# Encoder layer with experts: sines and cosines copied by VectorE, and the output projection's inputs loaded and prepared during attention

**Trace summary.** One profiled execution on the slowest core, in us unless ns is written; L12 is line 12 of the kernel. 1 busy time (PEld: TensorE's weight loads), 2 busy tenths in 40 slices (PEclk: granted clock), 3 DMA queues, 4 the chain that ended last, 5 costly groups with the idle time before them and its releaser, 6 DMA issues.

```text
span 2249.7 us, 29028 instructions; the slowest of 8 cores (2209.9 to 2249.7 us)
## 1 busy us (share of the span) xinstructions
PE 1610.0 (72%) x10720; PEld 958.2 (43%) x10720; DVE 606.5 (27%) x1586; ACT 712.1 (32%) x976; POOL 300.1 (13%) x245
## 2 busy tenths in 40 slices
PE   3899617888888119972398977978779687796840
PEld 2443203334444004562276654645546464464520
DVE  4633304521111018836122111111111111110128
ACT  5523304479998105430021111111111011111123
POOL 0200000000000007650011010110101101010015
PEclk9997658778888559755699776777778677777765
DMA  8999999999998973329699999999999999999936
GB/s 214 114 128 110 114 141 109 110 130 112 109 109 98 109 149 104 117 95 223 137 209 226 199 200 193 208 218 200 199 197 211 214 199 196 194 204 220 166 108 235
DMA packets 66313, 367.20 MB, mean 163 GB/s; under 512 B 8448, under 2 KB 10880, under 8 KB 52864
## 3 DMA queue, kind: packets, MB, share of 16 engines
q0 software_dynamic: 40112, 232.07, 71.5%
q1 hardware_dynamic: 26064, 133.28, 18.6%
HBM read 532.38 MB, written 116.72 MB: 289 GB/s over the span
## 4 chain that ended last, share of the span: by engine, by line
PE 59%; another core or an unknown queue 11%; ACT 9%; DVE 8%; DMA 6%; issue 5%; SPq 1%; DVEq 0%; POOL 0%; ACTq 0%; POOLq 0%
PE ps L657 13%; PE ps L659 12%; PE ps L673 12%; ACT ptb L810 6%; PE ps L445 4%; PE ps L533 3%; PE ps L574 2%; PE ps L546 2%; DMA cosT<-rsc 2%; DMA xg<-h_rows,idxi 2%; PE ps L595 2%; DMA xt<-x 1%; PE ps L471 1%; PE ps L421 1%
## 5 line engine op out<-in xcount | busy, mean ns | idle before, releaser
L657 PE MATMUL ps<-xgT,wch 128*128 128x256 bf16 x2048 | 329.6, 316 | 145.7 <-DMA wch<-w_exp 143.7
L864 ACT ACTIVATE sa<-ps 128x256 f32<-128x256 f32 x256 | 98.3, 384 | 858.2 <-PE ps L659 858.1
L1216 DVE TENSOR_TENSOR actT<-ps,sa 128x256 bf16<-128x256 f32 x256 | 108.6, 424 | 875.2 <-ACT sa L864 872.9
L673 PE MATMUL ps<-wch,actT 128*128 128x512 bf16 x1024 | 313.6, 440 | 38.4 <-DMA wch<-w_exp 38.4
L657 PEld LDWEIGHTS ps<-xgT,wch 128*128 128x128 bf16 x2048 | 227.1, 112 | 260.5 <-issue 210.3
L659 PE MATMUL ps<-xgT,wch 128*128 128x256 bf16 x2048 | 324.2, 312 | 0.0
L810 ACT ACTIVATE ptb<-ps 128x1536 bf16<-128x1536 f32 x171 | 244.8, 1448 | 24.7 <-PE ps L533 20.5
L659 PEld LDWEIGHTS ps<-xgT,wch 128*128 128x128 bf16 x2048 | 228.6, 112 | 52.0
L673 PEld LDWEIGHTS ps<-wch,actT 128*128 128x128 bf16 x1024 | 110.6, 109 | 137.5 <-issue 117.8
L533 PE MATMUL ps<-qT,kT 96*128 96x512 bf16 x512 | 163.5, 436 | 1.0 <-DVEq L360 1.0
L546 PEld LDWEIGHTS ps<-vaug,ptb 128*128 128x128 bf16 x2048 | 81.3, 102 | 130.7 <-issue 130.0
(11 more groups left out here) (218 smaller groups left out, 1738.0 us busy)
## 6 DMA issues: line engine op xcount, KB each, us to landing
wch<-w_exp POOLq DMA_DIRECT2D x40, 2048.0 KB, 73.3
w_early<-w_exp POOLq DMA_DIRECT2D x24, 3072.0 KB, 286.2
wch<-w_early SPq DMA_DIRECT2D x24, 3072.0 KB, 25.4
wch<-w_exp POOLq DMA_DIRECT2D x40, 1024.0 KB, 80.9
xt<-x SPq DMA_DIRECT2D x16, 512.0 KB, 8.9
xe<-x SPq DMA_DIRECT2D x16, 512.0 KB, 5.3
moe_acc<-r SPq DMA_DIRECT2D x16, 512.0 KB, 3.8
rt<-moe_acc SPq DMA_DIRECT2D x16, 512.0 KB, 4.1
```

The lines of the kernel that those rows point to most:

```text
L657: pe.matmul(gb[:, 0:CAP], lhsT=T.wgate(sl, k, j), rhs=T.xgT[e_ % 2][:, k, :], start=(k == 0), stop=(k == 7))
L673: i_ = pe.matmul(T.pst[ct][:, dh * 512:(dh + 1) * 512], lhsT=T.actT[ft % 4][:, ct * 128:(ct + 1) * 128], rhs=T.wdown(sl, j, dh), start=(ft ...
L864: act.activation(out=T.sa[ft % 2][:], in_=bank(4 + ft % 2)[:, 0:CAP], func=AF.Silu).then_inc(s["m_sa"], 1)
L1216: dve.tensor_tensor(out=T.actT[ft % 4][:], in0=bank(4 + ft % 2)[:, CAP:2 * CAP], in1=T.sa[ft % 2][:], op=ALU.mult).then_inc(s["m_act"], 1)
```

**Timings so far.**

- median of 3 runs: 2237.06 us
- profiled execution: 2250.71 us, span of its slowest core 2249.7 us
- spans of the 8 cores: 2209.9 to 2249.7 us
- TensorE busy: 1610.0 us (72%)
- ScalarE busy: 712.1 us (32%)
- VectorE busy: 606.5 us (27%)
- GpSimd busy: 300.1 us (13%)
- GpSimd's DMA queue: 232.07 MB, 71.5% of the 16 engines' span
- SyncE's and other hardware queues: 133.28 MB, 18.6%

**Computes.**

```python
# per core: x (2048, 1024) float32; one layer
h = layer_norm(x, emb_ln_g, emb_ln_b)
proj = h @ w_in                         # 384 q latents, 256 kv latents, 32 rope key, 2*512 conv
attn = mla_attention(proj[..., :384], proj[..., 384:640], proj[..., 640:672], positions, ...)
#   8 heads of 64+32 (rope) columns, value 64; rope multiplies by
#   cos and sin of position * inv_freq; full softmax over 2048 keys
conv = conformer_conv(proj[..., 672:], ...)     # GLU, depthwise width 31, LayerNorm, silu
mix = concat([attn, conv]) @ w_o                # output projection
h = layer_norm(ALPHA * h + mix, ln1_g, ln1_b)
moe = expert_choice_moe(h, w_router, w_gate, w_up, w_down)  # 16 experts, 256 tokens each
h = layer_norm(ALPHA * h + moe, ln2_g, ln2_b)
```

**Modification.** The full-width tables `cosT` and `sinT` and their 32 transfers go. VectorE copies the rows of one block to four groups of partitions, into two buffers each, at the head of each block's latents. The loads of stage 5's tables and its first 7 tiles of x are issued after the load of `wo`, during attention, into memory that is free from then on, and VectorE prepares the tables after the 25th of 32 attention groups.

```diff
-        self.cosT = al("cosT", [128, S], F32)
-        self.sinT = al("sinT", [128, S], F32)
+        self.cosb = [al("cosb", [128, 512], F32) for _ in range(2)]
+        self.sinb = [al("sinb", [128, 512], F32) for _ in range(2)]
...
# wr, wrg, g0e, b0e, g1, b1, g1pk, b1pk, bh, bl, blf and the 7 buffers xe
# are allocated before attn_tok instead of after attnT
...
 # dve_program, stage 2
-    dve.wait_ge(s["trig_dma"], 16 * 32)
+    dve.wait_ge(s["act_sin"], 2)
     def latents(b):
+        for j in range(4):
+            dve.tensor_copy(out=T.sinb[pb][32 * j:32 * (j + 1), :], in_=T.rsc[0][32 * b:32 * (b + 1), :]).then_inc(s["c_trig"], 1)
+            dve.tensor_copy(out=T.cosb[pb][32 * j:32 * (j + 1), :], in_=T.rsc[1][32 * b:32 * (b + 1), :]).then_inc(s["c_trig"], 1)
         for j in range(5):
...
+        dve.wait_ge(s["c_trig"], 8 * (b + 1))
-        dve.tensor_tensor(out=T.t1[64:96, :], in0=bank(4 + f % 4)[64:96, :], in1=T.cosT[64:96, bs], op=ALU.mult)
+        dve.tensor_tensor(out=T.t1[64:96, :], in0=bank(4 + f % 4)[64:96, :], in1=T.cosb[pb][64:96, :], op=ALU.mult)
...
 # dve_program, stage 3
+    def prepare():      # the same instructions that stood at the head of stage 5
+        dve.wait_ge(s["ld_e"], 16 * 7)
+        ...
     for g in range(H * 4):
...
+        if g == 24:
+            prepare()
...
 # sp_program
-    sp.wait_ge(s["act_sin"], 2)
-    for blk in range(4):
-        for i, dst in enumerate((T.sinT, T.cosT)):
-            for j in range(4):
-                sp.dma_start(out=dst[32 * j:32 * (j + 1), blk * 512:(blk + 1) * 512], in_=T.rsc[i][blk * 32:(blk + 1) * 32, :]).then_inc(s["trig_dma"], 16)
-    sp.wait_ge(s["trig_dma"], 16 * 32)
     stage_end(sp, s, 2)
     sp.wait_ge(s["cv_wo"], 16)
     sp.dma_start(out=T.wo[:], ...)
-    stage_end(sp, s, 3)
-    stage_end(sp, s, 4)
     # loads of wr, g0e, b0e, g1, b1, g1pk, b1pk (ld_e)
+    for t in range(NRX):
+        sp.dma_start(out=T.xe[t % NRX][:], in_=X.x[t * 128:(t + 1) * 128, :]).then_inc(s["e_xt%d" % (t % NRX)], 16)
+    stage_end(sp, s, 3)
+    stage_end(sp, s, 4)
     for it in range(NT + 8):
         t = it
-        if t < NT:
-            if t >= NRX:
-                sp.wait_ge(s["e_z"], 2 * (t - NRX + 1))
+        if NRX <= t < NT:
+            sp.wait_ge(s["e_z"], 2 * (t - NRX + 1))
             sp.dma_start(out=T.xe[t % NRX][:], ...)
```

More of the change, by code:

```diff
@@ L232, in __init__ @@
         ar.release(self.hT, self.wl, self.cqb, self.ckvb, *self.cqn, *self.ckvn, *self.sqq, self.rq, self.rk, self.t1, self.t2, *self.rot)
-        ar.release(*self.rsc, self.cosT, self.sinT, self.Wqn, self.Wqr, self.Wqs, self.Wk2, self.Wv)
+        ar.release(*self.rsc, *self.cosb, *self.sinb, self.Wqn, self.Wqr, self.Wqs, self.Wk2, self.Wv)
         ar.flush()
         self.wo = al("wo", [128, 8, D], BF16)
+        self.wr = al("wr", [128, 8, E], F32)
+        self.wrg = al("wrg", [128, 8, E], F32)
+        self.g0e = al("g0e", [128, D], F32)
+        self.b0e = al("b0e", [128, D], F32)
+        self.g1 = al("g1", [128, D], F32)
+        self.b1 = al("b1", [128, D], F32)
+        self.g1pk = al("g1pk", [128, 8], F32)
+        self.b1pk = al("b1pk", [128, 8], F32)
+        self.bh = al("bh", [1, D], BF16)
+        self.bl = al("bl", [1, D], BF16)
+        self.blf = al("blf", [1, D], F32)
+        self.xe = [al("xe", [128, D], F32) for _ in range(NRX)]
         self.attn_tok = al("attn_tok", [128, NT, 512], BF16)
@@ L246, in __init__ @@
         self.h1b = [al("h1b", [128, D], BF16) for _ in range(NRS)]
[L247 to L254, removed]
         self.brow = al("brow", [1, E], F32)
         self.aff = al("aff", [128, NT, E], F32)
[L257 to L260, removed]
         self.zt = [al("zt", [128, D], F32) for _ in range(NRZ)]
@@ L333 @@
     "bar cv_early cv_wl cv_wo "
-    "ld_ident ld_const ld_qkv ld_trig ld_cw ld_g0 pool_const dve_w dve_trig act_sin trig_dma dg "
+    "ld_ident ld_const ld_qkv ld_trig ld_cw ld_g0 pool_const dve_w dve_trig act_sin c_trig dg "
     "a_mv a_rs a_nm a_xn a_xg a_tr a_hT ld_g2 z_o "
@@ L1039, in latents @@
         dve.wait_ge(s["c_fill"], f + 1)
-        dve.tensor_tensor(out=T.t1[64:96, :], in0=bank(4 + f % 4)[64:96, :], in1=T.cosT[64:96, bs], op=ALU.mult).then_inc(s["c_t"], 1)
-        dve.tensor_tensor(out=T.t2[64:96, :], in0=bank(4 + f % 4)[96:128, :], in1=T.sinT[96:128, bs], op=ALU.mult).then_inc(s["c_outd"], 1)
+        dve.wait_ge(s["c_trig"], 8 * (b + 1))
+        dve.tensor_tensor(out=T.t1[64:96, :], in0=bank(4 + f % 4)[64:96, :], in1=T.cosb[pb][64:96, :], op=ALU.mult).then_inc(s["c_t"], 1)
+        dve.tensor_tensor(out=T.t2[64:96, :], in0=bank(4 + f % 4)[96:128, :], in1=T.sinb[pb][96:128, :], op=ALU.mult).then_inc(s["c_outd"], 1)
         dve.wait_ge(s["c_outd"], emptied(f)[1])
@@ L1056, in heads @@
             if kind == "x":
-                dve.tensor_tensor(out=T.t1[:], in0=out, in1=T.cosT[:, bs], op=ALU.mult).then_inc(s["c_outd"], 1)
+                dve.tensor_tensor(out=T.t1[:], in0=out, in1=T.cosb[b % 2][:], op=ALU.mult).then_inc(s["c_outd"], 1)
             elif kind == "s":
-                dve.tensor_tensor(out=T.t2[:], in0=out, in1=T.sinT[:, bs], op=ALU.mult).then_inc(s["c_outd"], 1)
+                dve.tensor_tensor(out=T.t2[:], in0=out, in1=T.sinb[b % 2][:], op=ALU.mult).then_inc(s["c_outd"], 1)
                 dve.wait_ge(s["c_outd"], emptied(f)[1])
@@ L1074, in dve_program @@
     stage_end(dve, s, 2)
+    def prepare():
+        dve.wait_ge(s["ld_e"], 16 * 7)
+        c = Count(s["e_prep"])
+        dve.tensor_scalar(out=T.g0e[:], in0=T.g0e[:], scalar1=ALPHA, scalar2=None, op0=ALU.mult).then_inc(c.up(), 1)
+        dve.tensor_scalar(out=T.b0e[:], in0=T.b0e[:], scalar1=ALPHA, scalar2=None, op0=ALU.mult).then_inc(c.up(), 1)
+        dve.wait_ge(c.sem, 2)
+        dve.tensor_copy(out=T.bh[:], in_=T.b0e[0:1, :]).then_inc(s["e_bh"], 1)
+        dve.wait_ge(s["e_bh"], 1)
+        dve.tensor_tensor(out=T.blf[:], in0=T.b0e[0:1, :], in1=T.bh[:], op=ALU.subtract).then_inc(s["e_bh"], 1)
+        dve.wait_ge(s["e_bh"], 2)
+        dve.tensor_copy(out=T.bl[:], in_=T.blf[:]).then_inc(s["e_bh"], 1)
+        dve.tensor_scalar(out=T.g1[:], in0=T.g1[:], scalar1=ALPHA, scalar2=None, op0=ALU.mult).then_inc(c.up(), 1)
+        dve.tensor_scalar(out=T.b1[:], in0=T.b1[:], scalar1=ALPHA, scalar2=None, op0=ALU.mult).then_inc(c.up(), 1)
+        for k in range(8):
+            dve.tensor_scalar(out=T.wrg[:, k, :], in0=T.wr[:, k, :], scalar1=T.g1pk[:, k:k + 1], scalar2=None, op0=ALU.mult).then_inc(s["e_wrg"], 1)
     for g in range(H * 4):
```

**Predicted.** The whole core was taken to wait for transfers in two places: 46 + 87 = 133 us won, 54 given back beside the conversion, leaving 79; 2237 - 79 = 2158 us, 8 times in 10 between 2115 and 2195.

**After the run.** New time over old: 0.9711, so faster.

The change took the kernel from a median of 2241.38 us (2233.56 to 2250.41, 4 runs) to 2177.53 us (2163.6 to 2189.31, 4 runs): ratio 0.9711, 95% interval 0.9629 to 0.9794, 64 us less at the medians. The profiled execution has a span of 2162.6 us on its slowest core, 0. The granted clock differed between executions and dies: after the change the two executions with 0.82 to 0.84 on all cores took 2163.6 and 2168.0 us and the two with 0.75 to 0.80 on one die or both 2187.1 and 2189.3, and in the profile before it was 0.75 on the die of the slowest core, 5; so stages are compared on core 0, whose mean clock was 0.818 and 0.820 in the two profiles.

The account below looks back on a forecast made before the run.

Parts of the forecast that it names:

- The first wait and the copies: Start of latent and head stage: TensorE's 48.8 us idle goes, copies cost some 5 us per block; 46 us kept.
- The second wait: Start of the output projection: TensorE's 87.1 us wait for small tables goes, since attention gives the loads 300 us.
- The pace beside the conversion: Output projection sharing DMA engines with the expert-weight conversion: about 20 us per tile, against 11 before.
- The time handed back: Output projection, 730 to about 830 us: 5 tiles where 9 would be made, giving back 50 to 60 us.
- The two halves: Savings at the latent stage and ahead of the projection, added: 46 + 87 = 133 us, projection starting near 695.
- The expert stage only moves: Expert stage: bound by its own transfers, it only moves earlier.
- The way to the other side: Projection and conversion delay each other, conversion ends 30 us late, copies add 15 us: 2250 us; slower by over 1%: 0.02.

Follow-up runs that it names:

- the loads alone: The change, but with cosT, sinT and the 32 transfers of the kernel before in place of the VectorE copies: 2152.51 us, ratio 0.9722.
- the copies alone: The kernel before with the VectorE copies instead of the 32 transfers, stage 5's loads staying after attention: 2159.55 us, ratio 0.975.

**Why the prediction was right, with two terms mis-sized.**

The main cause, shown: the change removes two waits for transfers, which lets the output projection start 147 us earlier on core 0 (824.3 to 676.9 us), and hands 77 us back, most of it because the projection then runs beside the conversion of expert weights that fills the DMA engines. Its time from first product to last router product grew from 173 to 250 us; with 8 of the 24 conversions left out it was 169 us at the same start. GpSimd, held in issuing conversions until 711 us, is the smaller part: with the early loads alone it was free before the projection began, and the stage still took 206.5 us. What is left, 70 us at the end of the stage, reaches the end of the kernel: 64 us at the medians, ratio 0.9711. The forecast was 79 us, 2158 us against a measured 2177.53. Two errors of the forecast partly cancelled: 14 us too little won ahead of the projection, some 23 too little handed back in it.

- **The first wait and the copies: right.** 46 us were forecast, 47.4 measured (first attention product at 448.3 before, 400.9 after). A VectorE copy of 32x512 float32 takes 0.41 us, 3.1 us for a block of eight, and VectorE then still waits 14.5 us for ScalarE, so the copies lie off the path.
- **The second wait: right in kind, larger than its row.** 87 us were taken from core 5; on core 0 the same wait is 99.9 us. Attention gave the early loads 261 us and not 300, which was enough: VectorE prepared the tables at 608 us. The wait in the kernel before, core 0, then three of its DMA issues and the two queues from 720 to 771 us:

```profile
PE ps L561 <- DMA b1pk<-ln_b_pk: 99.9, 1, 99.9
```

```profile
g0e<-emb_ln_g SPq DMA_DIRECT2D x1, 512.0 KB, 56.4
...
wr<-w_router SPq DMA_DIRECT2D x1, 64.0 KB, 49.6
...
b1pk<-ln_b_pk SPq DMA_DIRECT2D x1, 4.0 KB, 70.6
```

```profile
q0 software_dynamic: 1322, 5.28, 86.3%
q1 hardware_dynamic: 1114, 0.46, 5.8%
```

The router table `wr` is asked for first and has 1024 rows of 64 bytes. While it loads, SyncE's queue moves about one packet for each of the conversion's, and hardly any bytes; `g0e`, with 128 rows of 4 KB, is asked for 0.4 us later and lands 7 us after it. So about half of the 99.9 us, by this count, goes to the router table's short rows, though no run tried longer ones. With 8 of the 24 conversions left out, the kernel before waited 12.2 us there. The cores that ended attention last waited least (61.3 us on core 7, which asked for `wr` at 754 us), as the conversion was running out by then: attention ended between 705 and 741 us, and the projection began between 819 and 834.
- **The pace beside the conversion: right.** About 20 us per tile was estimated, 20.4 were measured, against 9.2 between stores in the kernel before. From 764 to 846 us the conversion's queue moved 1750 packets and SyncE's 1791, one for one. The Trainium skill, DMA: Bandwidth & Descriptors, section Queues, rings and completion order, says that each DMA engine takes turns between the queues that have work, packet by packet; the trace agrees. What the projection gets is thus counted in packets and not in bytes: its 1791 carried 5.45 MB, the other 1750 carried 7.00 MB. At 1791 packets in 82 us, a tile, which took 20.4 us, had about 450; its three transfers have 128 rows each. Longer rows or more store buffers were not tried.
- **The time handed back: the step that was mis-sized.** 50 to 60 us were to be given back; 77 us were, on core 0. The forecast's own figures, five tiles at 20 us where one takes 11, give 45, so the 54 it used was already above its working. Two things were missing. GpSimd could not start on the tiles until 711 us, since it was held in the issue of its last four conversions; the first store came 56 us after the projection's first product instead of 31, 25 us of the loss. And the conversion's queue was busy to 846 us, not 830, as the moved loads and stores took 24% of the engines' time; the next seven stores took 113 us instead of 63, the other 50. With the gain product of five tiles moved to VectorE, stage 5 ended 12 us earlier by the median of the cores: so about half of those 25 us came back.
- **The two halves were added as if they were independent; they are not.** With the copies alone the kernel took 0.975 of its time, with the loads alone 0.9722, with both, on another chip, 0.9711. Stage 5 ended at 928, 924 and 926 us in the three, against 997 before, though the projection began at 718, 720 and 675 (medians of the cores). The sum came out in the range because the term handed back was charged against both together, but either half alone brings nearly the whole gain; that the sum held is in this respect luck. The copies alone owe part of theirs to a short pause of the conversion, ahead of its last four pieces, into which their loads happened to fall: their projection waited 48.6 us instead of 99.9.
- **The expert stage only moves: right.** From its first to its last product it took 1036.7 us before and 1039.2 after on core 0.
- **The way to the other side did not come about.** The conversion did end some 16 us later on core 0 (846 instead of 830), but it is not waited for until the router is done, after 926 us.

Left open: the change was not timed on the chip of the halves, so whether it beats either half is not settled. Its two shortest executions, 2163.6 and 2168.0 us, are not below the halves' medians, 2159.55 and 2152.51 on their chip, and in the traces the stage ends within 5 us in all three.

**What to carry to other kernels.**

When a wait for a small transfer is long, look at what fills the DMA engines at that moment: 4 KB that land in 70 us beside a bulk stream and in 7 without it are waiting for the stream, and for the rows that stand ahead in their own queue. Count rows first: by the pace of `wr` here, 1024 rows in 49.6 us, the same 64 KB in 128 rows would take an estimated 6 us, which no run tried. Then moving the load earlier removes the wait, but the work that moves forward enters the same stream; price it per tile at the packet rate beside the stream, and expect that two such savings ahead of one stream's end do not add. Ask also what the issuing engine itself is doing: an engine that issues the stream may not be free for arithmetic until its last issue.

**What the runs showed of the hardware that was not expected.**

- GpSimd issued 20 of its 24 conversions by 75 us and the last four only at 708 us (693 before, 685 with the copies alone, 703 with the loads alone, 706 with five gain products on VectorE), in one batch. It sat 633 us in that issue. With 16 conversions it was never held. The engines emptied before the batch: their share fell to 0.25 from 700 to 710 us after the change, where it had been 0.88 in the ten microseconds ahead:

```profile
690.00:700.00 10.00, 0.00 (x0) 0.00 (x0) 0.00 (x0) 0.00 (x0) 0.00 (x0) 0.50 0.88 102
700.00:710.00 10.00, 0.00 (x0) 0.00 (x0) 0.00 (x0) 0.00 (x0) 1.87 (x3) 0.50 0.25 38
```

- This hold fills the chain that ended last in the profile after: 33% of the span is called issue there, against 5% before, though TensorE was at work for most of it. It points to a real wait of 27 us on TensorE and 32 on VectorE, not to a third of the kernel.
- A router table of 64 KB with 64-byte rows (1024 of them) took 49.6 us to land beside the conversion and 4.0 us without it; the table of 512 KB with 128 rows, behind it in the same queue, landed 7 us later. Beside this stream the number of rows costs, not the bytes.
